# A decoder layer on eight cores: the second gate's rows moved to the second norm, its ACT and GpSimd work reordered, unread products added on TensorE

**Profile.** How to read it: one execution, slowest core, us unless ns; L and a number is a source line. 1 busy time by engine, 2 the same in 40 slices (tenths; PEclk the granted TensorE clock), 3 DMA queues, 4 the chain that set the end, 5 groups by cost and what they waited for, 6 DMA issues and landing times.

```text
span 518.1 us, 9824 instructions; the slowest of 8 cores (512.9 to 518.1 us)
## 1 busy us (share of the span) xinstructions
PE 473.4 (91%) x3882; PEld 432.3 (83%) x3882; DVE 379.6 (73%) x637; ACT 261.5 (50%) x492; POOL 158.6 (31%) x117
## 2 busy tenths in 40 slices
PE   3478799999999999999988968999999999999993
PEld 0154699988998999988877968899999999999992
DVE  0162757799899998883675668876788888888864
ACT  2251785666767664642692384433334343434334
POOL 0001202111002322112343415434464646464503
PEclk9996899999999999989998979999999999999998
DMA  8999936678677877674248524489765565553002
GB/s 228 321 330 315 292 115 179 159 207 245 184 228 208 241 204 202 164 194 132 83 123 283 169 77 163 128 289 268 263 190 175 192 176 191 175 192 123 1 1 81
DMA packets 28060, 97.05 MB, mean 187 GB/s; under 512 B 3312, under 2 KB 4848, under 8 KB 27760
## 3 DMA queue, kind: packets, MB, share of 16 engines
q1 hardware_dynamic: 28016, 96.43, 61.9%
HBM read 95.37 MB, written 1.05 MB: 186 GB/s over the span
## 4 chain that ended last, share of the span: by engine, by line
PE 74%; DVE 9%; ACT 8%; DMA 6%; issue 2%; SPq 0%; DVEq 0%; ACTq 0%
PE ps L526 22%; PE ps L528 20%; PE ps L527 20%; DVE low L1274 4%; DMA raw<-in_xt 3%; PE ps L555 3%; DMA raw<-in_rows 3%; ACT w_hi L972 2%; PE ps L631 1%; PE ps L569 1%; DVE arena L1406 1%; PE ps L660 1%; ACT h_hi L1235 1%; ACT hx L1236 1%; PE ps L850 1%
## 5 line engine op out<-in xcount | busy, mean ns | idle before, releaser
L526 PE MATMUL ps<-h_hi,w_hi 128*128 128x258 f32 (+1 forms) x576 | 170.5, 296 | 7.5 <-DVE h_lo L1629 3.8
L1274 DVE TENSOR_TENSOR low<-raw,w_hi 128x1024 fp32r<-128x1024 f32 (+1 forms) x99 | 159.9, 1648 | 10.2 <-ACT w_hi L972 10.1
L528 PE MATMUL ps<-h_hi,low 128*128 128x258 f32 (+1 forms) x576 | 166.3, 289 | 0.0
L527 PE MATMUL ps<-h_lo,w_hi 128*128 128x258 f32 (+1 forms) x576 | 166.2, 289 | 0.0
L526 PEld LDWEIGHTS ps<-h_hi,w_hi 128*128 128x128 f32 x576 | 111.6, 194 | 14.4 <-issue 9.1
L528 PEld LDWEIGHTS ps<-h_hi,low 128*128 128x128 f32 x576 | 112.0, 195 | 0.0
L527 PEld LDWEIGHTS ps<-h_lo,w_hi 128*128 128x128 f32 x576 | 111.9, 194 | 0.1
L438 POOL TENSOR_TENSOR low<-raw,w_hi 128x1024 fp32r<-128x1024 f32 x27 | 70.0, 2592 | 122.4 <-ACT w_hi L972 111.4
L972 ACT ACTIVATE w_hi<-raw 128x1024 fp32r<-128x1024 f32 (+1 forms) x104 | 103.5, 1030 | 0.3
L526 PE MATMUL ps<-km_hi,w_hi 128*128 128x256 f32 x288 | 83.3, 289 | 1.9 <-DVE low L1274 1.4
L528 PE MATMUL ps<-km_hi,low 128*128 128x256 f32 x288 | 81.4, 283 | 0.0
(11 more groups left out here) (208 smaller groups left out, 616.6 us busy)
## 6 DMA issues: line engine op xcount, KB each, us to landing
raw<-in_rows SPq DMA_DIRECT2D x48, 512.0 KB, 8.3
raw<-in_wup SPq DMA_DIRECT2D x44, 512.0 KB, 3.7
raw<-in_win SPq DMA_DIRECT2D x24, 512.0 KB, 6.6
raw<-in_wdown SPq DMA_DIRECT2D x22, 512.0 KB, 3.7
raw<-in_xt SPq DMA_DIRECT2D x14, 512.0 KB, 10.2
raw<-in_xp SPq DMA_DIRECT2D x14, 512.0 KB, 3.7
raw<-in_wout SPq DMA_DIRECT2D x8, 512.0 KB, 6.6
resid<-in_xw SPq DMA_DIRECT2D x1, 1152.0 KB, 19.5
```

Source lines behind the costliest of these rows:

```text
L526: mm(dst, wh, xh, start=start, stop=False)
L527: mm(dst, wh, xl, start=False, stop=False)
L528: return mm(dst, wl, xh, start=False, stop=stop)
L1274: V.tensor_tensor(low_of(SLABS[s])[:, 0:n], raw_of(SLABS[s])[:, 0:n], w_hi[SLOT[s]][:, 0:n].bitcast(F32), ALU.subtract).then_inc(sem["lo_d ...
```

**Old kernel.**

- median of 3 runs: 519.97 us (518.24 to 520.62)
- the profiled execution: 519.96 us, span 518.1 us on its slowest core
- spans of the eight cores: 512.9 to 518.1 us, mean granted clock 0.968 to 0.982
- TensorE matmul busy: 473.4 us (91%)
- VectorE busy: 379.6 us (73%)
- ScalarE busy: 261.5 us (50%)
- GpSimd busy: 158.6 us (31%)
- TensorE on the chain that ended last: 74%; VectorE 9%, ScalarE 8%, DMA 6%

**Reference program.**

```python
# x (1, 2048, 1024) float32, one layer; c (1, 1024)
mod = silu(c) @ ada_w + ada_b                       # 6 x 1024 columns
sh1, sc1, gt1, sh2, sc2, gt2 = split(mod, 6)
h = rms_norm(x, norm1_g) * (1 + sc1) + sh1
q, k, v, g_out, a_lr, u = split(h @ w_in)
o = gla_chunked(q, k, v, log_sigmoid(a_lr @ w_alpha + b_alpha) / 16)   # 4 heads, chunks of 64
o = rms_norm(o, gla_norm_g) * silu(g_out)
u = u_val * sigmoid(u_gate)                         # u split in two
u = silu(group_norm(conv31(u))) @ conf_pw_w + conf_pw_b
x = x + gt1 * (concat(o, u) @ w_out)
h = rms_norm(x, norm2_g) * (1 + sc2) + sh2
z_gate, z_val = split(conv3(h @ w_up), 2)           # 2 x 2816 channels
x = x + gt2 * ((silu(z_gate) * z_val) @ w_down)
return rms_norm(x, final_g)
```

**Change tried.** The 8 row blocks of the second gate leave the feed-forward loop. Their loads now stand in the stream ahead of the weights of `gate 0`, `val 0` and `gate 1`; their products follow the second norm's sum of squares in one bank, `ps[2]`, and are turned at the start of the loop's second pass. In the second norm ScalarE now writes the modulated block first and rounds it from that result with a copy, one block behind; before, it computed the modulation twice. VectorE's remainder waits for that copy, and GpSimd waits for all 8 remainders instead of 7 before it goes on with `val 1`. TensorE gets matmuls of 256 columns whose results nobody reads: 26 in all between the row blocks of the opening, 4, 2, 6 and 8 further on in the opening, and 14 ahead of the output projection.

```diff
@@ -105,11 +105,8 @@
     STREAM += ([("x", _n + 1)] * (_n + 1 < NPRE) + _next[:1] + (_rows(_n - 1) if 1 <= _n < 13 else [])
                + [("xt", _n + 2)] * (_n + 2 < NPRE) + _next[1:])
 NPE = len(STREAM)
-STREAM += [("pw", 0), ("vv", 0), ("vv", 1), ("vv", 2), ("vv", 3)] + SLABS[NPS + 1:SLAB["down", 0]]
-for _s in range(SLAB["down", 0], len(SLABS)):
-    STREAM.append(SLABS[_s])
-    if SLABS[_s][0] == "down" and 1 <= SLABS[_s][1] <= 4:
-        STREAM += _rows(11 + SLABS[_s][1])
+STREAM += [("pw", 0), ("vv", 0), ("vv", 1), ("vv", 2), ("vv", 3)] + SLABS[NPS + 1:SLAB["val", 1]]
+STREAM = STREAM[:-3] + [("row", 5 * KD + _k) for _k in range(KD)] + STREAM[-3:] + SLABS[SLAB["val", 1]:]
 ENTRY = {n: e for e, n in enumerate(STREAM)}
 NR, NS = 12, 8
 
@@ -186,12 +183,6 @@
 BANKS += [(n, 4 + (i + 2) % 4) for i, n in enumerate(_four)]
 _next = 4 + (len(_four) + 2) % 4
 for _n in ([(n, i) for i in range(2, HT) for n in ("gate", "val")] + [("ms3", 0)]):
-    if _n[0] == "gate" and 2 <= _n[1] < 6:
-        BANKS.append((("mid", 10 + _n[1]), _next))
-        _next = 4 + (_next - 3) % 4
-    elif _n == ("gate", 6):
-        BANKS.append((("turned", 5), _next))
-        _next = 4 + (_next - 3) % 4
     BANKS.append((_n, _next))
     _next = 4 + (_next - 3) % 4
 BANK = dict(BANKS)
@@ -209,7 +200,7 @@
     "alr sg_ready u_ready tap first_tap product part qk_in v_in vt_done v_ready low_done state_ready kt_ready sc_ready "
     "o_sq o_scaled oss_ready o_ln o_rstd o_gated o_hi o_lo gate_in gate_ready "
     "mid_added turned_out cent_done cent_sq cent_out var_done gn_ln gn_rstd gn_done gn_silu pin_hi pin_lo pw_out p_hi p_lo "
-    "y_added sq2 sq2_sum ms2_done ln2 rstd2 x2 h2 edge h2_lo scale2_ready "
+    "y_added sq2 sq2_sum ms2_done ln2 rstd2 x2 h2 edge h2_hi h2_lo scale2_ready "
     "conv_in conv_mid conv_done silu_done s_prod s_hi s_lo down_done d_added sq3 sq3_sum ms3_done ln3 rstd3 out_ready x3 out_scalar stored"
 ).split()
 
@@ -500,7 +491,7 @@
 
             for s in range(NPS, len(SLABS)):
                 if s == SLAB["val", 0] + 2:
-                    pool.wait_ge(sem["h2_lo"], KD - 1)
+                    pool.wait_ge(sem["h2_lo"], KD)
                 if HI[s] == "pool":
                     round_hi(s)
                 if LO[s] == "pool":
@@ -732,6 +723,11 @@
                               start=True, stop=True)
                 return last
 
+
+            def keep_busy(dst, count):
+
+                for _ in range(count):
+                    mm(dst[:, 0:256], wk_hi[:, 0, 0:P], wk_hi[:, 0, 0:256], start=True, stop=True)
 
             pe.wait_ge(sem["c_silu"], 1)
             early_rows(0)
@@ -747,22 +743,28 @@
                 row_part(KD + k, ps[5], k == 0, k == KD - 1)
                 if k % 2:
                     prefix_ka(1, k // 2, k // 2 + 1)
+                if k < KD - 1:
+                    keep_busy(ps[3], 2 if k % 2 else 5)
             early_turned(1)
             prefix_ka(1, 4, 5)
+            keep_busy(ps[3], 4)
             pe.wait_ge(sem["mod_sum"], 2)
             for k in range(KD):
                 g = k % 4
                 last = mm(ps[5][32 * g:32 * g + 32, 0:NKA], mod[:, k:k + 1].broadcast_to([P, 32]), wk[:, k, :], start=(k < 4), stop=(k >= 4))
             last.then_inc(sem["bias_done"], 1)
             prefix_ka(1, 5, 7)
+            keep_busy(ps[3], 2)
             pe.wait_ge(sem["bias_ready"], 1)
             mm(ps[5][:, 0:NKA], ones[:, :], bias, start=True, stop=True).then_inc(sem["bias_done"], 1)
             prefix_ka(1, 7, KD)
+            keep_busy(ps[3], 6)
 
             for n in range(NPRE):
                 own = PLAN[n]
                 if n == 0:
                     prefix_at(0)
+                    keep_busy(ps[3], 8)
                     project(own[0], whole, ready=[("h_lo", k + 1) for k in range(KD)])
                 elif n + 1 < NPRE:
                     prefix_ka(n + 1, 0, 4)
@@ -902,6 +904,7 @@
 
                 return mm(dst, ones[:, :], hx[:, m, 0:n], start=first, stop=last)
 
+            keep_busy(ps[1], 14)
             for m in range(KD):
                 project(("out", m), front, ready=[("o_lo", k + 1) for k in range(4)] + [("p_lo", k + 1) for k in range(4)])
 
@@ -909,6 +912,8 @@
                 pe.wait_ge(sem[done], count)
                 last = mean_square(ps[1][:, 0:OUTW], OUTW, m, m == 6, m == 7)
             last.then_inc(sem["ms2_done"], 1)
+            for m in range(5 * KD, 6 * KD):
+                row_part(m, ps[2], m == 5 * KD, m == 6 * KD - 1)
 
             def down(ht):
                 s = SLAB["down", ht]
@@ -924,10 +929,9 @@
                         last.then_inc(sem["slab_done"], 1)
 
             for ht in range(HT):
-                if 2 <= ht < 6:
-                    middle_rows(10 + ht)
-                elif ht == 6:
-                    last_turned(5)
+                if ht == 1:
+                    pe.wait_ge(sem["mid_added"], 13)
+                    row_turned(ps[3][:, 0:8])
                 if ht:
                     project(("gate", ht), front)
                     project(("val", ht), front)
@@ -946,6 +950,8 @@
                                          k == 0, k == KD - 1)
                             if k == KD - 1:
                                 last.then_inc(sem["slab_done"], 1)
+                if ht == 1:
+                    pe.wait_ge(sem["mod_sum"], 6)
                 if ht:
                     down(ht - 1)
             down(HT - 1)
@@ -1230,16 +1236,23 @@
             splits(SLAB["gate", 0] + 4)
             act.wait_ge(sem["ms2_done"], 1)
             rstd(rstd_b[:, 0:OUTW], ps[1][:, 0:OUTW], "ln2", "rstd2", 0, 1.0 / D)
+
+            def rounded(k):
+                act.wait_ge(sem["h2"], k + 1)
+                A(h_hi[:, k, EDGE:OUTW], hx[:, k, EDGE:OUTW], ACT.Copy).then_inc(sem["h2_hi"], 1)
+
             for k in range(KD):
                 act.wait_ge(sem["x2"], k + 1)
-                A(h_hi[:, k, EDGE:OUTW], hx[:, k, EDGE:OUTW], ACT.Identity, scale=scale2[:, k:k + 1], bias=mod[:, 24 + k:25 + k])
                 A(hx[:, k, EDGE:OUTW], hx[:, k, EDGE:OUTW], ACT.Identity, scale=scale2[:, k:k + 1], bias=mod[:, 24 + k:25 + k])\
                     .then_inc(sem["h2"], 1)
-
+                if k != 1:
+                    rounded(max(k - 1, 0))
+            rounded(KD - 1)
+
+            act.wait_ge(sem["row_done"], 6 * KD)
+            A(mid[:, :], ps[2][:, 0:256], ACT.Copy).then_inc(sem["mid_added"], 1)
             for ht in range(HT):
                 splits(SLAB["val", ht] + 4)
-                if 2 <= ht < 6:
-                    pair_out(10 + ht)
                 for i, name in enumerate(("gate", "val")):
                     n = HT * i + ht
                     act.wait_ge(*through((name, ht)))
@@ -1605,7 +1618,7 @@
                 V.tensor_tensor(hx[:, k, EDGE:OUTW], resid[:, k, HALO:W], rstd_b[:, EDGE:OUTW], ALU.mult).then_inc(sem["x2"], 1)
 
             def modulated_lo(k):
-                dve.wait_ge(sem["h2"], k + 1)
+                dve.wait_ge(sem["h2_hi"], k + 1)
                 V.tensor_tensor(h_lo[:, k, EDGE:OUTW], hx[:, k, EDGE:OUTW], h_hi[:, k, EDGE:OUTW].bitcast(F32), ALU.subtract)\
                     .then_inc(sem["h2_lo"], 1)
 
@@ -1634,9 +1647,9 @@
                 modulated_lo(k)
 
             for ht in range(HT):
+                if ht == 1:
+                    row_sum(5, ps[3][:, 0:8])
                 splits(SLAB["val", ht] + 3)
-                if ht == 6:
-                    row_sum(5, bank(("turned", 5))[:, 256:264])
                 b = ht % 2
                 for tap in (1, 0):
                     for i, name in enumerate(("gate", "val")):
```

**Forecast.** The prediction took the feed-forward loop to be bound by TensorE. Its terms, -5.2 + 1.2 - 3 - 1.2 = -8.2 us, with a little taken off for the clock, gave 512.5 us, range 509 to 517.

**Outcome.** The kernel now needs 1.4% less time.

| | before | after |
|---|---|---|
| median of five executions | 519.97 us | 511.55 us (511.1 to 514.64) |
| ratio to the kernel before | | 0.986, 95% interval 0.9831 to 0.9888 |
| profiled execution, slowest core's span | 518.1 us | 509.7 us |
| spans of the eight cores | 512.9 to 518.1 us | 504.3 to 509.7 us |
| mean granted clock of the cores | 0.968 to 0.982 | 0.984 to 0.996 |

A forecast was written before the change was run, and what follows sets the result against it.

The forecast's parts named there:

- Row blocks out of the loop: Feed-forward loop: four pairs at 1.00 us and a turning of 1.68 us go, 5.7 us less; replacement matmuls cost 0.5 us.
- The row products are covered by the wait for the norm: Second norm: the moved row products run in TensorE's wait for the norm and are covered there.
- The norm starts 2.9 us later: Second norm: the second value block's load comes late, so the reciprocal root starts near 304.2 us rather than 301.3 us.
- 1.7 us back from GpSimd waiting for the last remainder: Second norm: the last remainder took 2.21 us beside GpSimd's pass, others 0.42 us; the new wait gives 1.7 us back.
- Unread products in the opening: Opening: granted clock was 0.61 in a 13 us stretch; if it holds at 2.4 GHz, 3 us less.
- Unread products ahead of the output projection: Ahead of the output projection: 14 products lie in a 2.1 us wait; the following 0.66 clock comes back as about 1.2 us.
- the sum of -8.2 us: Whole kernel: -5.2 us loop, +1.2 us second norm, -3 us opening, -1.2 us ahead of the output projection.

The follow-up runs named there:

- the last experiment: The changed kernel with ScalarE rounding the second value block's weights behind the norm instead of ahead of its reciprocal root: 507.14 us, ratio 0.9785.

**Why the prediction was right, and where its terms were off.**

The forecast was 512.5 us (509 to 517) and the kernel took 511.55 us, from 519.97 us. The gain has two main causes of similar size. The first is that the second gate's row work left the feed-forward loop, which is bound by TensorE: from its first to its last convolution step the loop took 187.8 us and takes 181.2 us, 6.6 us less. Against that stands a later second norm, which starts 5.6 us behind the last output block instead of 2.7 us. With the row work alone put back, both went back and the kernel took 513.23 us, so on balance the move is worth 1.7 us on the slowest core and 2.9 us in the mean of the eight. The second is the clock, which the unread products hold up in the opening above all: without any of them the kernel took 513.9 and 514.5 us, so they are worth some 2.6 us, 1.8 us in the mean.

- **Row blocks out of the loop, forecast 5.7 us less 0.5 us for the new turning.** Right in mechanism, undersized. The sum took four pairs at the 1.00 us of their own lines on the chain. A pass with a pair took 9.8 us against 8.6 us without, so a pair cost 1.2 us; the old turning cost its pass 1.8 us; and the turning that replaced it costs nothing, as the pass that holds it took 8.63 us before and 8.64 us after. The whole is 6.6 us where 5.2 us were forecast.
- **The row products are covered by the wait for the norm.** Right. On the slowest core they ran for 3.66 us in one piece, and TensorE was idle for 4.36 us behind them.
- **The norm starts 2.9 us later, because the loads of a ring of 12 buffers move.** Right: 2.9 us in the mean of the cores, 4.3 us on the slowest, where the load took 5.05 us instead of the 3.7 us assumed. Most of it comes from ScalarE, which rounds that late block before it turns to the norm: with the rounding of this one block moved behind the norm's reciprocal root, the norm started 3.7 us behind the last output block and the kernel took 507.14 us. The remaining 1.0 us has other causes, which were not separated.
- **1.7 us back from GpSimd waiting for the last remainder.** This is the step that failed. The excess was real: the operation took 2.21 us beside GpSimd's pass and takes its usual 0.4 us alone. By "SBUF — State Buffer", section "Who interferes with whom", of the Trainium skill, a VectorE operation with two SBUF inputs and a GpSimd operation that reads SBUF block each other through a shared port, and the later one waits; the trace agrees, as the remainder began at 310.64 us inside a GpSimd pass of 2.39 us that had begun at 310.17 us. What was wrong is that it lay on the path in full. Behind its wait for the norm TensorE ran at half clock, was late itself, and waited for that remainder for 0.2 us only (0.2 to 0.5 us on six cores, 1.1 us on two), by its waits in the kernel before (the wait for the norm, then the one for the last remainder):

```profile
PE ps L526 <- DVE h_lo L1629: 3.8, 1, 3.8
...
PE ps L526 <- DVE h_lo L1609: 0.2, 1, 0.2
```

  With the old order of ScalarE and GpSimd put back the kernel took 511.27 us, no measurable difference. The stretch from the first normed block to the first convolution step did shrink by 1.6 us as a mean over the cores, the size forecast, but by 2.4 us on the four cores whose clock stayed up and by 0.4 to 0.6 us on three at half clock, the slowest core among them.
- **Unread products in the opening, forecast 3 us.** The clock held, 1.00 instead of 0.61 from 39 to 52 us. The last prefix block starts 2.4 us sooner than before in the profiled executions, and 3 us sooner in the three variants that keep the fillers (the row work back in the loop, the old order, the late rounding). Without any filler it started at 223.7 us, against 222.9 us in the changed kernel's profile and 222.2 us in the three variants. So 0.8 to 1.5 us of it are shown to be the fillers': the kernel without them is 1.6 us sooner than the kernel before, with the same instructions up to there. On the two cores where the clock fell while row blocks were still landing, the block started at 221.2 us, as early as with fillers. Another 0.8 us lie between that block and the state sums, where no filler stands: there the clock fell for a shorter time, or not at all, on more cores than before.
- **Unread products ahead of the output projection, forecast 1.2 us.** They fell into the wait, and the following window went from 0.66 to 1.00, as forecast; the gain was 0.3 us up to the first output block and some 0.4 us in the projection, about 0.7 us. The step took all the half-clock time as lost. But at full clock too TensorE gets through only 11 and 13 matmuls in the two 2 us windows behind that wait, and 19 in the next, as its inputs come block by block; part of the half-clock time is waiting in any case.

One cost stood in no term. With the new order of loads a GpSimd pass began just ahead of VectorE's last addition of squares in the output projection on some cores, and on three cores that addition took 2.2 to 2.4 us, on the other five 0.42 us, where it was 1.3 to 1.4 us on all eight before. It is the same kind of collision as the one that the change removes at the second norm. On these three cores the projection took about 1.9 us longer. The norm then started 4.3 to 4.9 us behind the last output block, against 5.5 to 7.0 us on the others, TensorE waited for it 1.8 to 2.3 us, and the clock stayed up.

So the sum of -8.2 us came closer to the measured -8.4 us than its terms deserve: the loop was too small by 1.4 us, GpSimd's wait and the output projection too large by 1.7 and 0.5 us in the total, and the opening by 1.1 us, if it is what remains of the fillers' 2.6 us behind the 0.7 us of the projection. That the sum still fits is luck. One thing stays open. Taken out one at a time, the unread products cost 2.6 us, the row move 1.7 us and the new order nothing measurable, 4.3 us of 8.4 us together; in the mean of the cores it is 1.8, 2.9 and 0.1 us of 7.0 us. Part of the rest is that the parts depend on each other: with the row work in the loop the new order took the stretch behind the norm from 12.0 to 10.9 us. Part comes from where the clock falls: without the row move the kernel is already 5.2 us below the one before (513.23 against 518.42 us), 4.7 us of that ahead of the norm in the stage means, more than the fillers' removal alone gave back. A stretch ahead of the norm in which TensorE is busy throughout took 17.2 us on a core whose clock stayed up and 20.4 us on one where it was down for about 7 us, with the same program, and one profile of each kernel does not separate that chance from a real interplay of the parts.

**What to carry to other kernels.**

What an interruption costs an engine-bound loop is the difference between a pass with it and a pass without it, not the length of its own line. When loads are put earlier into a shared ring, follow the ring by its length to the block that now waits, and then look at which engine reaches that block ahead of something urgent: one operation moved behind the norm was worth 4.4 us here, 3.8 us in the mean of the cores. A GpSimd pass that is kept away from one VectorE operation can land beside another: look where it goes. And where TensorE idles for some microseconds ahead of a stage, its clock decides how much shorter work on the other engines brings.

**What the runs showed of the hardware.**

- In the changed kernel waits for the norm of 1.8 to 2.9 us (cores 3, 2, 5 and 7) left TensorE's granted clock at 1.00. Behind waits of 3.0 us (core 4), 3.6 us (core 6), 3.7 us (core 1) and 4.36 us (core 0) it stood at 0.50, for about 3 us on core 4 and about 7 us on the others. These are two levels of one clock: 11 matmuls of 258 columns in 2 us against 18. "TensorE: Matmul & The Clock Gate" of the Trainium skill, Part 1, says that the gate has only these two activity levels, and the trace agrees in that means between 0.50 and 1.00 stand only in windows that hold a change.
- From the second norm to the first convolution step the same program took 9.5 to 9.6 us on cores at full clock and 11.4 to 11.6 us on cores at half clock. With the old order of ScalarE's work both kinds took 12.0 us, and with the shorter wait of the last experiment, with all clocks at 1.00, the eight agreed within 0.1 us.
- A VectorE addition or subtraction of two SBUF blocks of 256 or 258 columns took 0.42 us alone, and where it began inside a GpSimd pass over a weight block it ended about 0.3 us behind that pass: the last remainder of the kernel before began at 310.64 us, ran for 2.21 us, and the pass ended at 312.56 us; the last addition of squares on core 3 of the changed kernel began at 293.96 us, ran for 2.19 us, and the pass ended at 295.86 us.
- What a fall of the clock costs where TensorE is busy throughout: from the last prefix transpose to the state sums 17.2 to 17.4 us at full clock, 18.8 to 19.0 us with about 3 us at half level, 20.3 to 20.5 us with about 7 us, on all 48 cores of the six profiles.
- With 46 matmuls of 256 columns that nobody reads in the opening, the first at 35.8 us on core 0, the clock of all eight cores stood at 1.00 from 36 to 60 us, where before each core had a stretch of lower clock somewhere.
